# The head and the tail of a weight stream: first pair issued first, last unit in column halves, root on ScalarE

## What was changed

It does four things. (1) The stream's first pair is issued ahead of the small loads, and the norm weights come as 40 more columns of `consts`, so there are two small loads instead of three. (2) The last unit comes in two DMAs, each with 256 of the columns of either half, on semaphores of their own. (3) The whole second output group is computed in column halves, each in a PSUM bank of its own (the group's and `LAST_BANK`), with squares and weighing done by halves. (4) The root is taken with ScalarE's Sqrt from the summed squares, then VectorE's reciprocal and one Newton step; a Sqrt on a constant is run ahead, after the norm's weights have been spread.

```diff
...
         def raw_place(u):
             return raw[:, raw_slot(u)[0], u % 2, :]
 
+        def last_columns(unit, half):
+
+            return unit.rearrange("p (r n) -> p r n", r=2)[:, :, 256 * half:256 * half + 256]
+
         def split_parts(u):
 
             what, i = UNITS[u]
...
 
         def group_bank(*job):
             return ps[:, GROUP_BANKS[GROUPS.index(job)], :]
+
+        def out_half(half):
+
+            return ps[:, LAST_BANK if half else GROUP_BANKS[GROUPS.index(("out", 1))], 0:256]
 
         def silu_part(name):
             return silu[:, SILU_GATES.index(name), :]
...
                 if v == len(UNITS) // 2 - 1:
 
                     sp.dma_start(raw[:, slot, 0, :], stream[v // WOVEN, :, v % WOVEN, 0, :]).then_inc(raw_in[slot], 16)
-                    sp.dma_start(raw[:, slot, 1, :], stream[v // WOVEN, :, v % WOVEN, 1, :]).then_inc(last_in, 16)
+                    for half in range(2):
+                        sp.dma_start(last_columns(raw[:, slot, 1, :], half),
+                                     last_columns(stream[v // WOVEN, :, v % WOVEN, 1, :], half)).then_inc(last_in[half], 16)
                     return
                 sp.dma_start(raw[:, slot, :, :], stream[v // WOVEN, :, v % WOVEN]).then_inc(raw_in[slot], 16)
 
+            pair(0)
             sp.dma_start(x_again[:, :, :], own_rows).then_inc(small_in, 16)
-            sp.dma_start(nw[:, :], norms).then_inc(small_in, 16)
             sp.dma_start(cst[:, :], consts).then_inc(small_in, 16)
-            for v in range(PAIRS):
+            for v in range(1, PAIRS):
                 pair(v)
             sp.dma_start(ik_raw[:, :, :], ikw).then_inc(ik_in, 16)
             for v in range(PAIRS, len(UNITS) // 2):
...
                 nc.scalar.activation(ix[:, n % 2, :], ps[:, MISC, :], ACT.Relu).then_inc(misc_free, 1)
 
             def row_squares(g):
-                act.wait_ge(used, group_done(("out", g)))
-                at_least(act, row_sq, g)
-                nc.scalar.activation(sq_out[:, :], group_bank("out", g), ACT.Square,
-                                     accum_out=ssq[:, g:g + 1]).then_inc(row_sq, 1)
+                if g:
+
+                    for half in range(2):
+                        if half == 0:
+                            act.wait_ge(half_done, 1)
+                        else:
+                            act.wait_ge(used, group_done(("out", 1)))
+                        act.wait_ge(row_sq, 1 + half)
+                        nc.scalar.activation(sq_out[:, 0:256], out_half(half), ACT.Square,
+                                             accum_out=ssq[:, 1 + half:2 + half]).then_inc(row_sq, 1)
+                    return
+                act.wait_ge(used, group_done(("out", 0)))
+                nc.scalar.activation(sq_out[:, :], group_bank("out", 0), ACT.Square,
+                                     accum_out=ssq[:, 0:1]).then_inc(row_sq, 1)
+
+            def root_of_total(it):
+
+                act.wait_ge(misc_full, MISC_AT[it] + 1)
+                nc.scalar.activation(root[:, 1:2], ps[:, MISC, 0:1], ACT.Sqrt, bias=root[:, 0:1],
+                                     scale=1.0 / D).then_inc(root_ready, 1)
 
             def own_squares():
-                act.wait_ge(small_in, 48)
+                act.wait_ge(small_in, 32)
                 nc.scalar.activation(junk[:, :, :], x_again[:, :, :], ACT.Square,
                                      accum_out=r_own[:, 1:2]).then_inc(own_sq, 1)
 
...
                 for g in range(2):
                     act.wait_ge(post_full, g + 1)
                     nc.scalar.activation(post_b[:, g, :], ps[:, KEYS + g, :], ACT.Copy).then_inc(post_ready, 1)
+
+                nc.scalar.activation(root[:, 2:3], root[:, 0:1], ACT.Sqrt, bias=root[:, 0:1])
 
             own_squares()
             for it in SCHEDULE:
...
             def landed(u):
 
                 if u == len(UNITS) - 1:
-                    pe.wait_ge(last_in, 16)
                     return
                 slot, uses = raw_slot(u)
                 pe.wait_ge(raw_in[slot], 16 * (uses + 1))
...
                     pe.wait_ge(misc_free, turned_at(("um", k // 8)))
                 rows = m_own if name == "out" else y_of[name] if name in UPS else own
                 w = raw_place(u)
+                if (name, g) == ("out", 1):
+                    last = k == units_of(name) - 1
+                    for half in range(2):
+                        if last:
+                            pe.wait_ge(last_in[half], 16)
+                        for par in range(2):
+                            ins = mm(out_half(half)[T * par:T * par + T, :], m_own[:, k, :],
+                                     last_columns(w, half)[:, par, :], start=k == 0, stop=last)
+                        if last and half == 0:
+                            ins.then_inc(half_done, 1)
+                    ins.then_inc(used, 1)
+                    return
                 for par in range(2):
                     ins = mm(ps[T * par:T * par + T, GROUP_BANKS[p], :], rows[:, k, :], w[:, GC * par:GC * par + GC],
                              start=k == 0, stop=k == units_of(name) - 1)
...
                     spare_rows(it)
                 elif kind == "total":
                     misc_bank(it)
-                    for g in range(2):
-                        pe.wait_ge(row_sq, g + 1)
-                        ins = mm(ps[:, MISC, 0:1], twice, ssq[:, g:g + 1], start=g == 0, stop=g == 1)
+                    for part in range(3):
+                        pe.wait_ge(row_sq, part + 1)
+                        ins = mm(ps[:, MISC, 0:1], twice, ssq[:, part:part + 1], start=part == 0, stop=part == 2)
                     ins.then_inc(misc_full, 1)
 
         @block.vector
...
 
             def own_rows_weighed():
 
+                st.also(V.memset(root[:, :], EPS))
                 st.then(V.memset(mark[:, :], 0.0))
                 dve.wait_ge(own_turned, 1)
                 for g in range(2):
...
 
             def weigh_rows(g):
 
-                dve.wait_ge(row_sq, g + 1)
                 dve.wait_ge(post_ready, g + 1)
-                V.tensor_tensor(o_w[:, g, :], group_bank("out", g), post_b[:, g, :],
-                                ALU.mult).then_inc(weighed, 1)
+                if g:
+                    for half in range(2):
+                        at = slice(256 * half, 256 * half + 256)
+                        dve.wait_ge(row_sq, 2 + half)
+                        V.tensor_tensor(o_w[:, 1, at], out_half(half), post_b[:, 1, at], ALU.mult).then_inc(weighed, 1)
+                    return
+                dve.wait_ge(row_sq, 1)
+                V.tensor_tensor(o_w[:, 0, :], group_bank("out", 0), post_b[:, 0, :], ALU.mult).then_inc(weighed, 1)
 
             def row_factors():
 
-                a, y, u, z = [ssq[:, n:n + 1] for n in range(4, 8)]
-                total = ps[:, MISC, 0:1]
-                st.also(V.tensor_scalar(z, total, -0.5 / D, -0.5 * EPS, ALU.mult, ALU.add))
-                st.then(V.tensor_scalar(a, total, 1.0 / D, EPS, ALU.mult, ALU.add))
-                st.then(V.tensor_scalar(u.bitcast(I32), a.bitcast(I32), 1, None, ALU.logical_shift_right))
-                st.then(V.tensor_scalar(y.bitcast(I32), u.bitcast(I32), -1.0, RSQRT_SEED, ALU.mult, ALU.add))
-                for _ in range(3):
-                    st.then(V.tensor_scalar(u, y, y, z, ALU.mult, ALU.mult))
-                    st.then(V.tensor_scalar(y, u, 1.5, y, ALU.add, ALU.mult))
+                y, u, z = [ssq[:, n:n + 1] for n in range(5, 8)]
+                dve.wait_ge(root_ready, 1)
+                st.also(V.tensor_scalar(z, ps[:, MISC, 0:1], -0.5 / D, -0.5 * EPS, ALU.mult, ALU.add))
+                st.then(V.reciprocal(y, root[:, 1:2]))
+                st.then(V.tensor_scalar(u, y, y, z, ALU.mult, ALU.mult))
+                st.then(V.tensor_scalar(y, u, 1.5, y, ALU.add, ALU.mult))
 
             own_rows_weighed()
 
...
                 elif kind == "rows":
                     weigh_rows(it[1])
                 elif kind == "total":
-                    dve.wait_ge(misc_full, MISC_AT[it] + 1)
                     row_factors()
 
-            dve.wait_ge(weighed, 2)
+            dve.wait_ge(weighed, 3)
             for g in range(2):
                 V.scalar_tensor_tensor(out=o_rows[:, g, :], in0=o_w[:, g, :], scalar=ssq[:, 5:6], in1=x_again[:, g, :],
                                        op0=ALU.mult, op1=ALU.add).then_inc(final, 1)
...
```

More of the change, by code:

```diff
@@ L96 @@
 GROUP_A, MISC, KEYS, SCORES, GROUP_B, MEM_SCORES = 0, 1, 2, 3, 6, 7
+LAST_BANK = MEM_SCORES
 KSTEPS = []
@@ L475, in then, with build @@
         self.eng.wait_ge(self.sem, self.n)
-def build(nc, stream, own_rows, consts, norms, ikw, post_w, out):
+def build(nc, stream, own_rows, consts, ikw, post_w, out):
     with ExitStack() as ctx:
@@ L535, in build @@
         spared, _ = place("spared", [P, SEQ], F32R, at=at_score)
-        cst, _ = place("cst", [P, 2 * P + 4])
```

(19 more changed lines are left out.)

## What the kernel has to compute

```python
h = rms_norm(x, pre_norm_w)
z = h @ w_in                                   # 2048 x 17,488, columns split among the mixers
...
merged = (jax.nn.sigmoid(g_ret) * (y_ret @ w_up_ret)
          + jax.nn.sigmoid(g_dsa) * (y_dsa @ w_up_dsa)
          + jax.nn.sigmoid(g_mem) * (y_mem @ w_up_mem))
out = merged @ w_o                             # 2048 x 2048
return x + rms_norm(out, post_norm_w)          # rms over all 2048 columns of a token's row
```

## The kernel as it stood

| what | value |
|---|---|
| time, 3 runs | 646.05, 646.88, 722.45 us; median 646.88 |
| the profiled execution's own time | 646.72 us |
| its span, slowest core (core 3) | 644.9 us; cores 0 to 3: 644.1 to 644.9, cores 4 to 7: 640.3 to 642.3 |
| PE, DVE, ACT, POOL busy | 91%, 26%, 24%, 4% |
| granted TensorE clock, by core | 0.988 to 0.995 |
| DMA | 210.10 MB, mean 326 GB/s |

### One profiled run, no edit

How to read it: one execution, slowest core, us unless ns; L and a number is a source line. 1 busy time by engine, 2 the same in 40 slices (tenths; PEclk the granted TensorE clock), 3 DMA queues, 4 the chain that set the end, 5 groups by cost and what they waited for, 6 DMA issues and landing times.

```text
span 644.9 us, 9707 instructions; the slowest of 8 cores (640.3 to 644.9 us)
## 1 busy us (share of the span) xinstructions
PE 584.8 (91%) x4048; PEld 343.3 (53%) x4048; DVE 169.7 (26%) x329; ACT 151.6 (24%) x329; POOL 23.6 (4%) x31
## 2 busy tenths in 40 slices
PE   4669999999999999999999999999998999967664
PEld 2125567665766655545675566666665568312111
DVE  2031232432231337311792330001332410201002
ACT  1111443242432421122110311123453222000010
POOL 1000300000000000000000000000000000000000
PEclk9989999999999999999999999999998999999998
DMA  8999999999999999999999999999999999999992
GB/s 242 335 337 335 335 338 331 329 321 333 337 341 327 337 336 338 333 337 338 330 322 336 333 336 339 336 326 339 340 327 338 314 331 335 340 340 342 328 336 97
DMA packets 29564, 210.10 MB, mean 326 GB/s; under 512 B 3409, under 2 KB 3537, under 8 KB 4305
## 3 DMA queue, kind: packets, MB, share of 16 engines
q1 hardware_dynamic: 29522, 209.50, 97.1%
HBM read 208.96 MB, written 0.52 MB: 325 GB/s over the span
## 4 chain that ended last, share of the span: by engine, by line
PE 70%; DMA 26%; DVE 3%; SPq 1%; issue 0%; ACT 0%; DVEq 0%; ACTq 0%
PE ps L969 27%; DMA raw<-stream 26%; PE ps L1118 7%; PE ps L989 5%; PE ps L1097 5%; PE ps L1047 4%; PE ps L1098 3%; PE ps L1099 3%; PE ps L1049 3%; PE ps L1048 3%; PE ps L1003 2%; PE ps L1017 1%; PE ps L1092 1%; PE ps L1160 1%; PE ps L1169 1%; DVE pw L1446 0%
## 5 line engine op out<-in xcount | busy, mean ns | idle before, releaser
L969 PE MATMUL ps<-raw,own 128*64 128x512 f32 x832 | 201.0, 610 | 11.6 <-DMA raw<-stream 11.5
L969 PEld LDWEIGHTS ps<-raw,own 128*64 128x64 f32 x832 | 53.7, 138 | 100.1 <-issue 78.8
L1407 DVE SCALAR_TENSOR_TENSOR tr<-ps,nw,tr 128x512 fp32r<-128x512 f32 (+1 forms) x48 | 31.8, 662 | 136.5 <-ACT tr L807 136.4
L825 ACT ACTIVATE ut<-ps,nw 128x512 f32<-128x512 f32 (+1 forms) x48 | 29.6, 616 | 142.6 <-PE ps L1092 119.9
L1047 PE MATMUL ps<-tile,tr 128*128 128x256 f32 (+3 forms) x160 | 58.2, 364 | 0.0
L989 PEld LDWEIGHTS ps<-raw,q 128*64 128x64 f32 x768 | 44.1, 137 | 22.8 <-issue 21.4
L989 PE MATMUL ps<-raw,q 128*64 128x128 f32 x768 | 51.5, 276 | 2.4 <-DVE tr L1407 1.2
L1118 PE MATMUL ps<-raw,ut 128*64 128x128 f32 x768 | 52.3, 279 | 0.0
L796 ACT ACTIVATE kz<-ps 128x512 f32<-128x512 f32 (+1 forms) x48 | 25.3, 527 | 111.0 <-PE ps L989 110.7
L1049 PE MATMUL ps<-tile,tr 128*128 128x256 f32 (+3 forms) x160 | 50.4, 315 | 0.0
L1048 PE MATMUL ps<-tile,tr 128*128 128x256 f32 (+3 forms) x160 | 50.4, 315 | 0.0
(11 more groups left out here) (185 smaller groups left out, 514.5 us busy)
## 6 DMA issues: line engine op xcount, KB each, us to landing
raw<-stream SPq DMA_DIRECT2D x197, 1024.0 KB, 15.3
raw<-stream SPq DMA_DIRECT2D x2, 512.0 KB, 18.5
ik_raw<-ikw SPq DMA_DIRECT2D x1, 640.0 KB, 24.9
x_again<-own_rows SPq DMA_DIRECT2D x1, 512.0 KB, 3.3
out<-o_rows SPq DMA_DIRECT2D x2, 256.0 KB, 2.5
cst<-consts SPq DMA_DIRECT2D x1, 130.0 KB, 3.9
nw<-norms SPq DMA_DIRECT2D x1, 20.0 KB, 3.2
post_row<-post_w SPq DMA_DIRECT2D x1, 8.0 KB
```

The source lines that it names most:

```text
L825: nc.scalar.activation(dst, src, ACT.Copy, scale=nw[:, col:col + 1]).then_inc(u_ready, 1)
L969: ins = mm(ps[T * par:T * par + T, GROUP_BANKS[p], :], rows[:, k, :], w[:, GC * par:GC * par + GC], start=k == 0, stop=k == units_of(name) ...
L1407: V.scalar_tensor_tensor(out=lo, in0=ps[:, keys_bank(n), 0:columns(m)], scalar=nw[:, col:col + 1], in1=hi.bitcast(F32), op0=ALU.mult, op1= ...
```

## On the chip

About level: a run takes 0.23% less time than it did.

| | before | after |
|---|---|---|
| median time, 22 runs each | 646.11 us | 644.74 us |
| ratio, 95% interval | | 0.9977, 0.9966 to 0.9987 |
| the profiled execution's own time | 646.72 us | 645.03 us |
| its span, slowest core | 644.9 us (core 3) | 643.2 us (core 6) |
| mean span of the eight cores | 642.8 us | 641.5 us |

The change is worth 1.5 us by the ratio (0.23% of 646.1; 0.8 to 2.2 by the interval), 1.4 by the two medians. It is a small gain, clear of the noise and far inside 2%. Some executions of either kernel, up to 722 us, had cores at a lower granted clock; the ratio leaves them out.

A forecast was written before the change was run, and what follows sets the result against it. The prediction took the weight stream, not an engine, to set the time at both ends. Its terms, 0.7 + 1.8 - 0.1 = 2.4 us off 646.9 us, led to a forecast of 644.4 us, range 642.7 to 646.6.

The forecast's parts named there:

- What bounds the ends: At both ends of the run, the weight stream sets the time: its start, its length, and what follows the last landing.
- the tail: Behind the last landing: shorter matmuls, squares and root were to take 1.8 us less together.
- The term of the head: Start of the stream: issuing the first pair first saves one issue and 128 short rows, 0.7 us, from 0 to 1.4.
- the own rows: At the start: these rows would be ready some 3 us later, about when the first weights have landed.
- the ring of seven slots: At the start: seven slots for the weights absorb the later readiness of the own rows.
- The term of the halves: After the last landing: 256 columns instead of 512 follow, about 0.4 us off the matmuls and 0.3 off the squares.
- the shorter DMA rows: Loads of the last unit: its 1 KB rows would cost some 0.1 us.
- the 0.4 us that I had given the matmuls: After the last landing: 256 columns instead of 512 take about 0.4 us off 1.24 us of matmuls.
- The term of the root: End of the run: one ScalarE step, a hand-over and three VectorE steps take about 1.2 us, not 2.29; 1.1 less.
- The way to the other side: Before the root: two 1.28 us table loads if Square and Sqrt share none; about 647.7 us with nothing won at start.

## Looking back

### Why the time came out as forecast and two of its terms did not

**The main cause.** The gain of 1.5 us (0.8 to 2.2) is the shorter root: ScalarE's Sqrt, VectorE's reciprocal and one Newton step, where VectorE had made a first guess and three Newton steps. With that part alone the kernel took 644.81 us against 646.38, ratio 0.9969, as good as the whole change (0.9977, intervals overlapping); the chain from TensorE's last output matmul to the first scaled row fell from 3.68 us to 2.33 on every core, and to 2.25 with everything in. I forecast 644.4 us and 2.4 us of gain (646.9 less 2.4 is 644.5); measured were 644.74 and 1.5. The range (642.7 to 646.6) held it. That the time came so close is partly luck: the gain was put 0.9 us too high, and the time of the kernel before, 646.9 from three runs, lay 0.8 us above the 646.1 of 22. Of the three terms, 0.7 for the head (the first weights issued first, one small load fewer), 0.7 for the column halves and 1.1 for the root, only the last was there in its full size.

**What bounds the ends: right, but for the point from which the tail counts (see the halves).** I had said that the weight stream sets the time at both ends, and no engine. The stream's length, from first to last packet, is 631.7 us before and 631.8 after (mean of the cores), the same with any part of the change alone to within 0.5 us. The span is that length, plus the start, plus what follows it. Only the chain behind the last matmul became clearly shorter, by 1.43 us.

**The term of the head, 0.7 us: not found.** I said that one issue and 128 short rows would be won. The first issue is at 0.72 us in both kernels and the first packet leaves at 1.8 to 1.9 (mean of the cores), whichever load it belongs to, and nearly the same bytes pass afterwards. With the head alone the time was 646.30 us against 646.38 (ratio 0.9994, 0.9981 to 1.0006, which by itself would still allow the 0.7). Behind the first packet, the first megabyte was under way 0.67 us sooner, the fourth only 0.06. From the core's first instruction, 4 MB were under way 0.16 us sooner with the new order, the mean of three kernels against three, within the scatter of the cores. So little or nothing is left of the 0.7 us; the runs don't tell which. The queue is busy without a break, and what the new order mainly does is to choose who waits. Here the own rows waited: they were used from 9.95 us and not from 5.56, so 4.4 us later where I had said some 3, and the first projection matmul went from 11.34 to 13.49 us. That the ring of seven slots would absorb this was right: the later start cost nothing that any run shows.

**The term of the halves, 0.7 us: missed, and this was a misreading of the rows.** I took the last weight load, at 635.88 us and marked as released by the stream after 0.55 us idle, for the moment from which TensorE's end is counted, and let 1.24 us of matmuls follow it. The last unit did land then, at 635.83. But the matmul row of the same stretch runs 3.65 us without a gap from 633.42, through four units: TensorE was still working off the pair that landed at 633.37, and the last unit's matmuls began at 636.04, in the same step of 0.43 us as all in the block. The 0.55 us are idle time of the weight loads alone. On six of the eight cores TensorE ended 3.70 us behind the landing of that pair; on the other two the last unit came 0.04 and 0.12 us too late for that. With only half a unit to land last, nothing in front of it moved: the block took 3.67 us again, and TensorE ended 3.72 us behind the pair's landing on all eight cores. Behind it, two squares of 0.38 us with a read of the accumulator of 0.19 each took nearly what one of 0.60 with its read had taken, so the last total came 0.71 us behind the matmuls instead of 0.79. With the halves alone the kernel took 646.31 us against 646.38 (ratio 0.9998, 0.9988 to 1.0008); within the change they are worth 0.08 us by the chain. The 0.1 us that I took off for the shorter DMA rows was about right: the last unit landed 1.33 us behind the one before it, against 1.24 as one load (means of the cores).

The test of this reading was to load the pair before the last in two single units too. Then TensorE waited for the last landing: it ended 0.70 or 0.71 us behind it on every core, against 1.22 in the mean of the changed kernel, so the 0.4 us that I had given the matmuls were there once the load ahead was small too. TensorE's end came 0.53 us closer to the stream's last packet, and the time was 643.78 us against 646.38 (ratio 0.9958, 0.9945 to 0.9972); by the time alone the further gain is likely and not shown, since the interval overlaps with that of the change. For DMA-bound transfers the Trainium skill, page "SBUF — State Buffer", section "The DMA setup-cost knee", gives the rule to coalesce into the largest single transfer, because of a fixed cost of about 2 us in each. In this queue, with several loads waiting, no such cost shows: the last unit landed 0.09 us later for being cut in two, and the stream was 631.6 us long with a further load cut, 631.8 without.

**The term of the root, 1.1 us: right, and 0.25 us short.** The step itself, from the root's first instruction to the first scaled row, went from 2.29 us to 639.03 - 637.92 = 1.11, so 1.18 less. Of these, 1.12 us are two Newton steps that fell away (from 639.07 to 640.19 in the kernel before); Sqrt and reciprocal take 0.56 us to the first Newton step (637.92 to 638.48), the shifted guess 0.62 (638.45 to 639.07). Whether the guess with fewer Newton steps would have been accurate enough was not tried. What I hadn't counted is its start. VectorE had been weighing the last rows when the total came and began 0.59 us behind it; ScalarE began 0.42 us behind. Together, from the start of the last total to the first scaled row, 2.88 us fell to 1.53.

**The way to the other side: half of it came true, at no price.** I had said that, if Square and Sqrt do not share ScalarE's table, two loads of 1.28 us would fall between the last squares and the root. Sqrt does load a table, 1.28 us at 618.77 us, but once, and the squares behind it run without another load; the Sqrt on a constant put it ahead of the last group, after which ScalarE was idle for 15 us. The Trainium skill, page "ScalarE: Activation LUTs", section "Table sets: the hidden batching unit", says that exp and sqrt lie in different sets and that cheap functions (it names relu, copy, identity and abs) are in every set. If Square counts among these, one load was to be expected and none between squares and root, and the trace agrees: one load, at 618.77 us, and none behind it.

### What to carry to other kernels

Before a smaller last load is given a price, look whether the engine that uses it has a gap in front of it: a releaser named on a weight-load row says little if the matmul row beside it runs through. If there is none, as here, the load one earlier sets the end, and that is the one to cut. A chain of tiny steps on one column behind the last matmul was worth every microsecond taken out of it here, 1.35 us, most of it two Newton steps that a better first value made needless, and a free engine beat a busy one by its earlier start as well (0.17 us). In front of a queue that stays full, the order of the loads brought the end nothing that these runs could show.

### What the runs showed of the hardware

The stream doesn't stop, it fades. The DMA view of the changed kernel from 626 to 637 us (core 6; 40 slices of 0.275 us, busy tenths and GB/s):

```profile
DMA  8999989969787798754333120000000000000000
GB/s 298 343 268 313 298 298 361 290 186 287 216 294 235 287 376 324 276 205 171 112 119 112 75 78 34 30 30 30 15 26 22 22 26 22 0 0 0 0 0 0
```

From about 630.7 us the rate falls from some 300 to 30 GB/s, and the last packets come at about 635.3: for more than 4 us the 16 DMA engines are busy for a smaller and smaller share. In the kernel before (core 3), the DMA engines' mean share from 634.0 to 635.5 us is 0.06, as much as one engine of 16; it is the number before the last in this row:

```profile
634.00:635.50 1.50, 1.50 (x10) 0.47 (x8) 0.00 (x0) 0.00 (x0) 0.00 (x0) 1.00 0.06 25
```

The whole fall had the same shape there (320, 345, 282, then 47 GB/s in the stretches of 4 us from 620, 624, 628 and 632). So the last loads seem to wait for one late engine (the packets don't name theirs), and land late though most of their bytes have long been there: the last two units, 1 MB, landed at 634.59 and 635.83. Why the engines end so far apart was not tried. What the stretch of 4 us from 632 moves at 47 GB/s would take 0.6 us at 337, so an even ending could bring the last landing forward by some 3 us, an estimate from these rows; the kernel would gain less, as TensorE's own work on the last units (0.9 us each) would then set its end.

Column halves cost TensorE next to nothing: 32 matmuls of 256 columns with 32 weight loads took 3.67 us, 16 of 512 columns with 16 loads 3.65.
